# Cross-attention: the order of V tiles and of V times Wo halves among the attention units

**Profile.** One profiled execution on the slowest core, in us unless ns is written; L12 is line 12 of the kernel. 1 busy time (PEld: TensorE's weight loads), 2 busy tenths in 40 slices (PEclk: granted clock), 3 DMA queues, 4 the chain that ended last, 5 costly groups with the idle time before them and its releaser, 6 DMA issues.

```text
span 2500.3 us, 31884 instructions
## 1 busy us (share of the span) xinstructions
PE 2459.6 (98%) x11688; PEld 2039.4 (82%) x11688; DVE 1405.9 (56%) x2273; ACT 800.7 (32%) x1492; POOL 95.3 (4%) x111
## 2 busy tenths in 40 slices
PE   8999999999999999999999999989999999999998
PEld 6868888888888888887788888988888888888876
DVE  5547788778542243435555743553687347744775
ACT  4234444544531131231233253452322012211224
POOL 1000000000000000021000030012000000000000
PEclk9999999999999999999999999999999999999999
DMA  5111111111211131221110042451111111111123
GB/s 196 42 34 43 51 43 51 51 43 51 59 42 50 50 117 43 83 85 47 43 46 21 26 143 85 135 179 49 43 51 50 50 51 46 46 51 51 42 62 124
DMA packets 236400, 160.93 MB, mean 64 GB/s; under 512 B 5294, under 2 KB 223571, under 8 KB 235298
## 3 DMA queue, kind: packets, MB, share of 16 engines
q1 hardware_dynamic: 229456, 132.66, 17.9%
q0 software_dynamic: 4976, 18.75, 2.1%
q10 hardware_dynamic: 1890, 8.43, 1.1%
HBM read 138.85 MB, written 20.97 MB: 64 GB/s over the span
## 4 chain that ended last, share of the span: by engine, by line
PE 95%; DVE 2%; DMA 1%; ACT 1%; issue 1%; SPq 0%; ACTq 0%; DVEq 0%; POOL 0%
PE bank L706 26%; PE bank L708 26%; PE bank L707 26%; PE bank L1011 1%; PE bank L840 1%; PE bank L1012 1%; PE bank L1013 1%; PE bank L1208 1%; PE bank L1210 1%; PE bank L1209 1%; PE bank L1064 1%; PE bank L1063 1%; PE bank L1065 1%; DMA wraw<-in_w_in_dram 1%; PE bank L851 1%; PE bank L852 1%
## 5 line engine op out<-in xcount | busy, mean ns | idle before, releaser
L706 PE MATMUL bank<-xhi,whi 128*128 128x512 f32 x1056 | 412.2, 390 | 2.5 <-issue 1.9
L708 PE MATMUL bank<-xhi,wlo 128*128 128x512 f32 x1056 | 411.7, 390 | 0.0
L707 PE MATMUL bank<-xlo,whi 128*128 128x512 f32 x1056 | 411.5, 390 | 0.0
L1776 DVE TENSOR_TENSOR wlo<-wraw,whi 128x1024 fp32r<-128x1024 f32 (+1 forms) x240 | 285.3, 1189 | 183.6 <-ACT whi L1242 134.4
L1249 ACT ACTIVATE whi<-wraw 128x1024 fp32r<-128x1024 f32 x132 | 139.3, 1056 | 573.5 <-PE bank L708 568.7
L706 PE MATMUL bank<-x4hi,whi 128*128 128x512 f32 x704 | 274.3, 390 | 0.0
L708 PE MATMUL bank<-x4hi,wlo 128*128 128x512 f32 x704 | 273.9, 389 | 0.0
L707 PE MATMUL bank<-x4lo,whi 128*128 128x512 f32 x704 | 273.9, 389 | 0.0
L706 PEld LDWEIGHTS bank<-xhi,whi 128*128 128x128 f32 x1056 | 198.7, 188 | 44.5 <-issue 2.2
L707 PEld LDWEIGHTS bank<-xlo,whi 128*128 128x128 f32 x1056 | 198.7, 188 | 41.5 <-issue 0.2
L708 PEld LDWEIGHTS bank<-xhi,wlo 128*128 128x128 f32 x1056 | 198.5, 188 | 41.5
(11 more groups left out here) (389 smaller groups left out, 4501.9 us busy)
## 6 DMA issues: line engine op xcount, KB each, us to landing
wraw<-in_w_in_dram SPq DMA_DIRECT2D x85, 512.0 KB, 3.9
wraw<-in_ffn_w_up_dram SPq DMA_DIRECT2D x44, 512.0 KB, 3.8
wraw<-in_xattn_wkv_dram SPq DMA_DIRECT2D x16, 512.0 KB, 3.9
wraw<-in_ffn_w_down_dram SPq DMA_DIRECT2D x16, 512.0 KB, 3.7
wraw<-in_ffn_w_down_dram SPq DMA_DIRECT2D x16, 384.0 KB, 3.2
xraw<-in_x_dram SPq DMA_DIRECT2D x4, 1024.0 KB, 10.2
x_spill<-xt SPq DMA_DIRECT2D x8, 512.0 KB, 3.0
conv_spill<-tv POOLq DMA_DIRECT2D x8, 512.0 KB, 3.1
```

Source lines behind the costliest of these rows:

```text
L706: pe.matmul(acc, whi[slot][:, k, :], xh, start=(k == 0), stop=False)
L707: pe.matmul(acc, whi[slot][:, k, :], xl, start=False, stop=False)
L708: last = pe.matmul(acc, wlo[slot][:, k, :], xh, start=False, stop=(k == k_tiles - 1))
L1776: dve.tensor_tensor(wlo[slot][:, 0:n, :], wraw[slot][:, 0:n, :], whi[slot][:, 0:n, :].bitcast(F32), ALU.subtract).then_inc(s_wlo, 1)
```

**Old kernel.**

- time, median of 3 runs: 2503.58 us (2502.45 to 2503.68)
- the profiled execution: 2501.92 us, span 2500.3 us
- TensorE busy (PE): 2459.6 us, 98%
- VectorE busy (DVE): 1405.9 us, 56%
- ScalarE busy (ACT): 800.7 us, 32%
- GpSimd busy (POOL): 95.3 us, 4%
- HBM traffic: 64 GB/s over the span
- chain that ended last: PE 95%, DVE 2%, DMA 1%, ACT 1%, issue 1%

**Computes.**

```python
def memory_cross_attention(h, mem_n, wq, wkv, wo):
    b, s, _ = h.shape
    m = mem_n.shape[1]                                   # 256
    q = (h @ wq).reshape(b, s, XATTN_HEADS, XATTN_HEAD_DIM)   # 4 heads of 256
    kv = mem_n @ wkv
    k = kv[..., :D_MODEL].reshape(b, m, XATTN_HEADS, XATTN_HEAD_DIM)
    v = kv[..., D_MODEL:].reshape(b, m, XATTN_HEADS, XATTN_HEAD_DIM)
    scores = jnp.einsum('bshd,bmhd->bhsm', q, k).astype(jnp.float32) * (XATTN_HEAD_DIM ** -0.5)
    probs = jax.nn.softmax(scores, axis=-1).astype(v.dtype)
    o = jnp.einsum('bhsm,bmhd->bshd', probs, v).reshape(b, s, D_MODEL)
    return o @ wo
```

**Change tried.** The list of tiles is put in another order: V tiles stand earlier, and `VO` lists the left halves of all four heads and then the right halves, where before it mixed them. Left-half tiles are now n = 0 to 3, the last of them the twelfth of the 16 tiles, where it was the fourteenth. The wait of the first four loads of the product asks for the stores of two left-half tiles in each of the two buffers, where it asked for one and three (each tile adds 32 to its buffer's semaphore).

```diff
--- before.py
+++ after.py
@@ -53,9 +53,9 @@
     X_TILES += [("k", 2 * _n), ("k", 2 * _n + 1), ("q", 3 + _n)]
 X_TILES += [("q", 7)]
 X_DENSE = len(X_TILES)
-X_TILES += [("v", 0), ("v", 1), ("o", 0), ("v", 2), ("v", 3), ("o", 1), ("v", 4), ("o", 2), ("v", 5), ("o", 3),
-            ("v", 6), ("o", 4), ("v", 7), ("o", 5), ("o", 6), ("o", 7)]
-VO = ((0, 0), (1, 0), (0, 1), (2, 0), (1, 1), (3, 0), (2, 1), (3, 1))
+X_TILES += [("v", 0), ("v", 1), ("v", 2), ("v", 3), ("o", 0), ("o", 1), ("v", 4), ("v", 5), ("o", 2), ("v", 6),
+            ("v", 7), ("o", 3), ("o", 4), ("o", 5), ("o", 6), ("o", 7)]
+VO = tuple((_h, _n) for _n in range(2) for _h in range(4))
 X_GROUPS = [(X_DENSE, X_DENSE + 2)] + [(X_DENSE + 2 + _n, X_DENSE + 3 + _n) for _n in range(14)]
 X_GROUPS += [(len(X_TILES),) * 2]
 T_XO = T_XQ + len(X_TILES)
@@ -555,7 +555,7 @@
                 else:
                     f = j - len(X_TILES)
                     for m in range(2):
-                        sp.wait_ge(s_vo_stored[m], (32, 96)[m] if f < 4 else 128)
+                        sp.wait_ge(s_vo_stored[m], 64 if f < 4 else 128)
                     load(t, t % 2, vo_spill[:, f, :, :])
             wup = tiles(ffn_w_up_2[0])
             t, c = T_FF, 0
```

**Outcome.** Change in run time: -0.2%.

| | before | after |
|---|---|---|
| time, median | 2503.27 us (12 runs) | 2497.33 us (12 runs, 2493.77 to 2498.86) |
| ratio to before | | 0.998, 95% interval 0.9972 to 0.9987 |
| the profiled execution | 2501.92 us, span 2500.3 us | 2498.05 us, span 2496.5 us |
| granted clock over the span | 0.994 | 0.994 |

A forecast was written before the change was run, and what follows sets the result against it. TensorE was taken as the bound, busy except for one hole: 6.64 us idle plus 2.6 us half clock, together 9.2 us, against 0.5 to 1 us of new waits; 8.6 off 2503.58 gives 2495.0 us, range 2493.0 to 2498.5.

The forecast's parts named there:

- The cause: At the first load of V times Wo: it leaves only after the last left-half tile's stores, 6.21 us on their way.
- Two units outlast the wait: Last left-half tile moves from one unit before the first load's split to three: 9.2 us more against ScalarE's 8.96 us.
- The hole closes: TensorE's idle behind the first load of V times Wo should go: 6.64 us gained.
- The last units' own wait: In the last two units, holding only attention, TensorE may wait 0.5 to 1 us for their exponentials.
- The half clock: After the hole, 1665.49 to 1671.77 us, two units take 6.3 us, 3.7 at full clock: 2.6 us back.
- The other side: Five product tiles in a row: stores queue to 10 us, ScalarE stands about 2 us per last tile; kernel takes 2505 us.

**Why the prediction was right in its cause and too high in its size.**

**The cause.** The prediction said that the first load of the product V times Wo was late because the last left-half tile stood one unit ahead of its split, and that three units ahead the load would be on time. That is the main cause of the measured 5.9 us (2503.27 to 2497.33 us). With the new order of tiles kept and only the loads' wait put back to the fourteenth tile, the kernel took 2503.38 us against 2502.71 us before (ratio 1.0003), ScalarE stood 8.9 us and TensorE 6.5 us, as before the change (8.96 and 6.64 us). With the V tiles moved up and the halves in the old order it took 2502.22 us (ratio 0.9997), with the same 6.5 us hole. The gain comes from the earlier start of the product's loads; the new order brings none without it.

**The size.** The prediction took 8.6 us off and gave a range of 2493.0 to 2498.5 us; the 2497.33 us measured lie near its upper end. It forecast a hole that closes, a half-clock stretch that is won back whole, and a small wait at the end. The first two did not happen.

**Two units outlast the wait.** The prediction set 9.2 us (two units of 4.61 us) against the 8.96 us that ScalarE stood, which leaves 0.24 us. In the trace after, the first load landed 1.9 us before ScalarE's split of it at 1655.49 us. The step was right, with more room than was worked out: the stores before this load took up to 4.9 us there, where those of before took 6.21 us beside a 1 MB copy. That the last left-half tile would get away from this copy was not in the prediction.

**The hole closes.** Here the prediction failed. It counted all of the 6.64 us of TensorE's idle as gained but for 0.5 to 1 us at the end; 2.39 us are left. It had looked at the first load alone. The second load left as soon as its slot was free, at 1653.28 us, 0.6 us behind a 1 MB copy that ScalarE issued and beside two tiles' stores, and took 7.78 us. ScalarE met it one unit after the first load and stood 1.99 us. Before, this load did no harm: it left 0.4 us behind the first one, when the copy had landed, took 4.5 us and was there before ScalarE came to it. With the copy started two units later in the changed kernel, the load took 4.0 us, ScalarE didn't wait for it, TensorE waited 1.40 us, and the kernel took 2495.25 us (ratio to before 0.997, against 0.998 of the change alone).

**The last units' own wait.** The term was 0.5 to 1 us; with the second load out of the way it measured 1.40 us, set by ScalarE's split, evacuation and exponentials in a row. A little too small. With the load late, this wait is part of the 2.39 us.

**The half clock.** The prediction took back all 2.6 us of the half-clock stretch. In the traces TensorE lost some 2.5 us to half clock before (matmuls at half clock from 1665.49 to about 1670.5 us) and still some 1.7 us after (about 1664.9 to 1668.3 us, behind the hole that stayed); both are estimates from the granted clock. So some 0.8 us came back. From the first matmul of a K tile to the last of the first product tile the trace after is 5.2 us shorter (172.4 to 167.2 us), of which 6.64 - 2.39 = 4.25 us is idle, where the forecast had 5.6 to 6.1 us, and the other 1 us or so is clock and small shifts, where it had 2.6 us.

**The other side.** The prediction feared that the stores of five product tiles in a row would queue, take 10 us and hold up ScalarE's evacuations. In the kernel after the longest of them took 7.4 us, beside the copy, and no evacuation waited for one. Traffic did take part of the gain, but through the second load, which the forecast didn't look at, and through the copy, which it didn't name.

**Where the hole of before came from.** The tile's place and the copy made it together. The kernel before with the copy alone started later took 2498.3 us against 2502.71 us (ratio 0.9985, 0.9976 to 0.9994): the critical stores took 3.08 us in place of 6.21, TensorE's wait behind the load fell from 6.64 to 3.37 us, and a wait of 1.36 us for ScalarE's own work followed. The Trainium skill says in "DMA: Bandwidth & Descriptors", section "Issuing engines are not separate DMA queues", that transfers started by ScalarE, SyncE and GpSimd run on the same 16 DMA engines and interleave. The traces agree: a load on SyncE's queue took 7.78 us with ScalarE's copy beside it and 4.0 us without.

**What stays open** is how much of each step is clock. The traces with the copy moved are the quickest executions of their kernels and kept the full clock in holes where other traces lost it. Among the executions whose granted clock over the span was 0.994, the kernel before has a median of 2503.07 us (21 executions), with the copy moved 2501.4 us (3), and with the new order 2498.05 us (3). So at the same clock the copy alone brought 1.7 us, close to its 1.9 us of idle, and the new order 5.0 us. The rest of the copy's 4.4 us by the medians is that more of its executions had a higher clock; whether the shorter hole is the reason is not shown.

**What to carry to other kernels.**

When a load is late and a change makes it early, work out the same sum for the next loads too, at their new times and with the transfers that will then run beside them: here the second load went from 4.5 to 7.78 us. Look also whether a large transfer with time to spare starts at the same moment as a critical one, on whatever engine's queue, and start it later. In the kernel before this alone brought 4.4 us by the medians, and 1.7 us at the same clock. A moved copy slows something else in its new place (a later load of the product took 9.1 us beside it, and 8.6 us in the changed kernel with the copy moved), so put it where that one has time too. To know whether a new order of work or an earlier transfer brought the time, keep the order and put the old wait back.

**What the runs showed of the hardware that was not expected.**

TensorE's clock did not follow the length of the hole alone. In the kernel after, 2.39 us without a matmul were followed by a stretch at 0.62:

```profile
1664.00:1668.00 4.00, 3.74 (x18) 3.65 (x19) 1.54 (x5) 1.15 (x4) 0.41 (x1) 0.62 0.83 266
```

In the kernel before with the copy moved, 3.37 us of idle and then 1.36 us left it at full clock:

```profile
1656.00:1660.00 4.00, 1.21 (x10) 1.22 (x11) 3.19 (x7) 4.00 (x9) 1.49 (x2) 1.00 0.34 99
1660.00:1664.00 4.00, 2.64 (x23) 2.40 (x22) 3.55 (x8) 2.72 (x8) 1.49 (x2) 1.00 0.86 241
```

The same happens in code that no kernel here changes. Between 1300 and 1350 us the granted clock was 0.90 in the trace before and 0.91 after, and full in both traces with the copy moved, whose executions are the quickest of their kernels (2489.67 us where the median is 2495.25, and 2494.5 us where it is 2498.3). A single trace is therefore no measure of what a small hole costs in clock; it takes many executions.
